# One attention step spread over one more engine: 1+e and the squares on GpSimd

## The chip, the cores and the metric

The kernel runs on the 8 cores of one Trainium2 chip. Each core computes one element of the batch, so the cores share nothing but the chip: core b gets x[b] and p[:, b] and the whole set of weights. The metric is the device time of the slowest core in microseconds. Five engines of a core matter here: TensorE (PE) for matrix products, VectorE (DVE), ScalarE (ACT), GpSimd (POOL), and SyncE (SP), which only issues DMAs.

## The reference, cut to what matters

Layer 0 is a pooling mixer, layer 1 is attention; both end in a residual add and a gated embedding add. What the change touches is the attention and what prepares it:

```python
k_sh = rms_norm(split_heads(k_all), k_norm)       # 16 heads of 64, over the head's 64 values
q = rms_norm(split_heads(q), b_q_norm[j])
logits = einsum('bhtd,bhsd->bhts', q, k) * 64**-0.5
mask = s_idx < t_idx
log_keep = where(mask, log_sigmoid(-logits), 0.0)
later = cumsum(log_keep, reverse=True) - log_keep
a = where(mask, exp(log_sigmoid(logits) + later), 0.0)
o = a @ v
x = x + (o * silu(z)) @ b_w_out
x = x + (p[i] @ ple_w[i]) * sigmoid(x @ ple_gate_w[i])
```

So each weight of a query on a key is beta times the product of (1 - beta) over all keys between the two, with beta = sigmoid(logit).

## The kernel before, in words

All activations stand transposed: 128 channels on the partitions, time on the free axis. The residual stream x stays in SBUF in f32 through the whole kernel (`xT`, 4 time tiles of 512 by 8 channel blocks). PE, DVE, ACT, POOL and SP each have their program in a function of their own (`pe_program`, `dve_program` and so on), written out by hand; an engine runs its list in order, and semaphores (`e.wait_ge(name, count)`) tie the lists together.

**Stages.** From 0 to about 318 us layer 0 runs; meanwhile POOL scales the weights of layer 1 by the norm gains (`pool_scale`, L389) and SP sends them to DRAM in bf16. After that the K, Q and V of the first channel block are computed, then the attention loop runs from 350 to about 1089 us, and the rest of layer 1 (output product, embedding add, stores) ends at 1195 us.

**The loop.** There are 160 steps: 8 channel blocks c (two heads each) by 20 steps. A step takes 512 queries (tile qt) by 256 keys (tile sk), from the latest keys to the first. Even and odd keys are separate products, so that two neighbouring keys are merged before the running product over keys. 32 of the 160 steps lie on the diagonal and work on half of the columns (lo = 256). In step n:

- PE: `pe_qk` (L630, masks L634) writes the logits of the even keys (par 0), later of the odd keys (par 1), into the same two PSUM banks. `pe_tri` (L647) and `pe_comp` (L655) accumulate the running sum in banks 2 and 3. `pe_av` (L672) multiplies the weights with V, odd keys (par 1) and even keys (par 0), into bank 4.
- ACT: `act_e` (L872) takes exp of both sets of logits, E0 and E1. `act_sp` (L883) takes ln of the merged product. `act_g` (L898) takes exp of minus the running sum.
- DVE: `dve_u` (L1108) makes U = 1 + E0, `dve_p` (L1114) makes P = (1 + E1) * U in place of E1, `dve_as` (L1124) and `dve_ae` (L1130) make the odd and even weights in bf16.

**Takes.** While block c is in the loop, the K, Q, V and Z of block c + 1 are computed between the steps: `pe_take` (L577, L581) spreads 8 or 32 matmuls over the three slots (`pe_fill`) of one step, or two steps for V. Such a group is a take. For K and Q, ACT squares it from PSUM (`act_pass1`, L836), one matmul (`pe_stat`, L597) sums the squares over the head, ACT takes ln and exp of -0.5 times that (L851, L857), and DVE multiplies PSUM by gain and root (`dve_take`, L1101). For Z, ACT makes 1/(1+exp(-z)) in three passes (L832, L843, L857) and DVE multiplies (L1095). V goes out in two DVE operations (L1072, L1083). The takes use PSUM banks 5 to 7 in turn. In the loop there are 56 takes of K or Q, 32 of Z and 28 of V. `dve_y1` (L1137) multiplies a finished output tile with its gate.

**POOL and SP in the loop.** POOL computes nothing between 318 and 1096 us; it issues four DMAs for the weights and embeddings of the tail. SP issues the loads of the next block's weights. In the last block there are no takes; 16 of the 32 output products (`pe_out1`, L616, and `dve_out1`, L1142) fill the slots from step 146 on.

Of the kernel before, what the change touches and what calls it, by code (L numbers as in the profile page):

```python
# [56 lines left out]
act_at, stat_at = {}, {}  # L57
for _i, (_c, _nm, _t) in enumerate(TAKES):
    if _nm != 'v':
        act_at[_i] = len(act_at)  # L60
    if _nm in 'kq':
        stat_at[_i] = len(stat_at)
# [7 lines left out]
FIRST_STAT = max(t for t in stat_at if t < N0)  # L70

# [59 lines left out]
def stat_bank(t):  # L131
    return 5 + stat_at[t] % 3 if t < N0 else 5 + (t + 2) % 3
# [6 lines left out]
def build_program(nc):  # L139
# [20 lines left out]
    wscr = {nm: nc.dram_tensor(f"wscr_{nm}", [NC_, 128, NC_, 128], BF16, kind="Internal").ap() for nm in 'kqvz'}  # L160

# [61 lines left out]

    Wout1 = xh1[:, 0:4, :].rearrange("p a (b n) -> p (a b) n", b=2)
# [70 lines left out]
    def sp_program():  # L295
# [34 lines left out]
    def pool_program():  # L330
# [70 lines left out]
    def pe_program():  # L401
# [45 lines left out]
        e.wait_ge(v_f, N0 - 2)  # L447
        pe_qk(e, 0, 0)
        for n in range(NT + 2):
# [6 lines left out]
            t, _, _ = fill_step(n - 1)  # L456
# [130 lines left out]

    def pe_stat(e, t):
        e.wait_ge(a_f1, act_at[t] + 1)
        if t < N0:  # L590

# [3 lines left out]
        else:  # L595
            e.wait_ge(v_f, t)
# [24 lines left out]
    def pe_qk(e, n, par):  # L621
# [4 lines left out]
        if n % NS == 0 and par == 0:  # L626
            e.wait_ge(v_f, max(ready(c, 'k'), ready(c, 'q')))
# [10 lines left out]
    def pe_tri(e, n):  # L638
# [4 lines left out]
        else:  # L643
            e.wait_ge(v_f, N0)
# [13 lines left out]
    def pe_av(e, n, par):  # L658
        c, qt, sk, j, lo = step_info(n)
        if par == 1:  # L660
# [4 lines left out]
            if n % NS == 0:  # L665
                e.wait_ge(v_f, ready(c, 'v'))
# [10 lines left out]
    def act_program():  # L677
# [48 lines left out]
        for n in range(NT + 2):  # L726
            t_done, _, _ = fill_step(n - 2)
# [86 lines left out]
    def act_sg(e, layer, tt, n):  # L814
# [6 lines left out]
        else:  # L821
            e.wait_ge(v_f, len(TAKES))
# [15 lines left out]
    def act_pass2(e, t):
        c, nm, tt = TAKES[t]
        a = act_at[t]  # L840
        if nm == 'z':
            e.wait_ge(a_f1, a + 1)
            e.activation(out=lnv[a % 2][:], in_=lnv[a % 2][:], func=AF.Ln, bias=1.0).then_inc(a_f2, 1)  # L843
        else:
            e.wait_ge(p_st, stat_at[t] + 1)
            if a >= 2:
                e.wait_ge(v_f, take_before(t, 2))
            else:

# [3 lines left out]
    def act_pass3(e, t):
        c, nm, tt = TAKES[t]
        a = act_at[t]
        e.wait_ge(a_f2, a + 1)
        e.activation(out=lnv[a % 2][:], in_=lnv[a % 2][:], func=AF.Exp, scale=-1.0 if nm == 'z' else -0.5).then_inc(a_f3, 1)  # L857

    def take_before(t, back):

        return next(s for s in act_at if act_at[s] == act_at[t] - back) + 1
# [39 lines left out]
    def dve_program():  # L901
# [49 lines left out]
        for n in range(NT + 4):  # L951
            if 1 <= n <= NT:
                dve_p(e, n - 1)
            if 2 <= n < NT + 2:
                dve_as(e, n - 2)
            if n >= 3 and SEQ[(n - 3) % NS][1] == 0 and n - 3 < NT:
                dve_y1(e, n - 3)
            t, _, _ = fill_step(n - 2)
            if t in act_at:
                dve_take(e, t)  # L960
# [113 lines left out]

    def dve_take(e, t):
        c, nm, tt = TAKES[t]
        b = take_bank(t)
        if nm == 'v':

            e.wait_ge(v_vo, 4 * c + tt + 1)  # L1080
            v4 = ps[:, b, :].rearrange("p (k two n) -> p k two n", two=2, n=128)
            dst = Vt2[c % 2][:, 4 * tt:4 * tt + 4, :].rearrange("p (k two) n -> p k two n", two=2)
            e.tensor_tensor(dst[:, :, 0, :], v4[:, :, 0, :], dst[:, :, 1, :], ALU.subtract).then_inc(v_f, 1)  # L1083
            return
        a = act_at[t]
# [46 lines left out]
    def dve_y1(e, n):  # L1132
# [95 lines left out]
```

## Time and profile before

| | |
|---|---|
| three runs | 1193.18, 1195.21, 1267.72 us; median 1195.21 |
| the profiled execution, slowest core (core 4) | span 1194.8 us; cores 1185.9 to 1194.8 us |
| busy over the span | PE 1054.0 us, DVE 939.5, ACT 872.9, POOL 179.5 |
| granted clock of TensorE, mean | 0.985 of 2.4 GHz |

The page gives each engine's busy time and the share of the span; the views by stretch, by line and in order of time, from which the rows below come, break that down. A core's span runs from its first to its last instruction. A group of instructions has one row: its busy time, the mean duration of one, and the idle time of its engine just before them.

### The profile page before, as it was taken

What the parts mean: (1) busy time and instruction counts of PE and PEld (TensorE: products, weight loads), DVE (VectorE), ACT (ScalarE), POOL (GpSimd) and SP (SyncE); (2) the same over time, 40 slices, a digit from 0 to 9 for tenths busy, and PEclk for the clock granted to TensorE, in tenths of its full rate; (3) what the DMA queues carried; (4) which work ended last, traced back from release to release, by engine and by line L of the source; (5) the groups of instructions that cost most, each with busy time, mean ns of one, the idle gap of its engine ahead of it and who ended that gap; (6) DMA issues with size and microseconds to landing.
All of it is one profiled execution on the core that took longest, in us unless ns stands there. A gap on an engine that the chain in (4) does not pass through costs nothing.

```text
span 1194.8 us, 21855 instructions; the slowest of 8 cores (1185.9 to 1194.8 us)
## 1 busy us (share of the span) xinstructions
PE 1054.0 (88%) x5781; PEld 439.3 (37%) x5888; DVE 939.5 (79%) x1212; ACT 872.9 (73%) x1211; POOL 179.5 (15%) x224
## 2 busy tenths in 40 slices
PE   4879999998989988889889889889889887999997
PEld 1324434443444323333333333333333332333443
DVE  3666877433559999999999999999999999896332
ACT  2343322357659999999999999999999998895222
POOL 2004555376400000000000000000000000002335
PEclk9989999999989999999999999999999998899999
DMA  8996666741000010000000000000000006301223
GB/s 158 206 241 155 157 158 154 176 109 18 1 28 1 19 27 10 2 20 18 1 19 18 2 19 10 10 18 10 10 19 10 2 1 106 63 1 45 75 76 115
DMA packets 67334, 68.36 MB, mean 57 GB/s; under 512 B 38672, under 2 KB 55056, under 8 KB 66320
## 3 DMA queue, kind: packets, MB, share of 16 engines
q1 hardware_dynamic: 63040, 44.06, 14.1%
q0 software_dynamic: 3744, 22.55, 10.1%
q8 instruction: 54, 0.88, 0.3%
q14 instruction: 64, 0.52, 0.2%
q10 hardware_dynamic: 432, 0.35, 0.1%
HBM read 66.41 MB, written 16.78 MB: 70 GB/s over the span
## 4 chain that ended last, share of the span: by engine, by line
PE 56%; ACT 18%; issue 13%; DVE 7%; DMA 4%; POOL 1%; ACTq 1%; DVEq 0%; another core or an unknown queue 0%; SPq 0%; POOLq 0%
PE ps L552 8%; ACT E L872 8%; PE ps L506 8%; PE ps L581 7%; PE ps L630 6%; PE ps L647 5%; PE ps L672 5%; ACT spb L883 3%; PE ps L532 3%; PE ps L616 3%; PE ps L634 3%; DMA Win<-a_w_in 3%; ACT lnv L857 2%; PE ps L549 2%; PE ps L577 2%
## 5 line engine op out<-in xcount | busy, mean ns | idle before, releaser
L872 ACT ACTIVATE E<-ps 128x1024 f32<-128x1024 f32 (+1 forms) x320 | 307.2, 960 | 24.6 <-PE ps L634 19.3
L1114 DVE SCALAR_TENSOR_TENSOR E<-E,U 128x1024 f32<-128x1024 f32 (+1 forms) x160 | 178.6, 1116 | 17.4 <-ACT E L872 4.9
L883 ACT ACTIVATE spb<-E 128x1024 bf16<-128x1024 f32 (+1 forms) x160 | 159.9, 999 | 6.5 <-DVE E L1114 5.8
L630 PE MATMUL ps<-QT,KT 64*128 64x512 bf16 (+1 forms) x640 | 119.9, 366 | 47.7 <-ACT E L872 40.9
L506 PE MATMUL ps<-xh,Win 128*128 128x512 bf16 x502 | 121.7, 395 | 13.5 <-DVE xh L988 9.4
L672 PE MATMUL ps<-ab,Vt 128*64 128x512 bf16 (+1 forms) x704 | 124.3, 365 | 1.0 <-DVE ab L1130 0.7
L647 PE MATMUL ps<-spb,cstb 128*128 128x256 bf16 (+1 forms) x377 | 87.5, 326 | 29.8 <-ACT spb L883 20.3
L1108 DVE TENSOR_SCALAR U<-E 128x1024 f32<-128x1024 f32 (+1 forms) x160 | 101.3, 633 | 2.8 <-ACT E L872 2.8
L366 POOL DMA_DIRECT2D xh<-b_w_out x1 | 0.6, 570 | 676.0 <-PE ps L581 676.0
L389 POOL TENSOR_SCALAR wsb<-wst,vecs_sb 128x256 bf16<-128x256 f32 x128 | 79.8, 627 | 138.9 <-DMA wst<-w_kv 102.8
L1124 DVE SCALAR_TENSOR_TENSOR ab<-E,gb_y 128x1024 bf16<-128x1024 f32 x67 | 82.0, 1224 | 9.1 <-ACT gb_y L898 6.0
L630 PEld LDWEIGHTS ps<-QT,KT 64*128 64x128 bf16 x640 | 35.9, 93 | 138.0 <-issue 132.9
L577 PE MATMUL ps<-wsl_v,xh 128*128 128x128 bf16 x1024 | 83.6, 220 | 1.2 <-ACT lnv L851 1.2
L1124 DVE SCALAR_TENSOR_TENSOR ab<-E,gb 128x1024 bf16<-128x1024 f32 (+1 forms) x80 | 80.5, 1007 | 5.2 <-ACT gb L898 2.9
L506 PEld LDWEIGHTS ps<-xh,Win 128*128 128x128 bf16 x512 | 51.1, 100 | 82.7 <-issue 27.9
L1130 DVE TENSOR_TENSOR ab<-E,gb_y 128x1024 bf16<-128x1024 f32 x67 | 81.5, 1216 | 0.0
L1130 DVE TENSOR_TENSOR ab<-E,gb 128x1024 bf16<-128x1024 f32 (+1 forms) x80 | 80.2, 1002 | 0.0
L785 ACT ACTIVATE ubuf<-ps 128x512 f32<-128x512 f32 x32 | 19.1, 597 | 79.8 <-PE ps L506 63.2
L898 ACT ACTIVATE gb_y<-ps 128x1024 f32<-128x1024 f32 x67 | 69.9, 1043 | 7.5 <-PE ps L647 5.9
L577 PEld LDWEIGHTS ps<-wsl_v,xh 128*128 128x128 bf16 x1024 | 64.4, 98 | 26.9 <-issue 17.0
L655 PE MATMUL ps<-spb,cstb 128*128 128x512 bf16 (+1 forms) x249 | 68.6, 355 | 3.6 <-ACT gb_y L898 2.1
L581 PE MATMUL ps<-xh,wsl_k 128*128 128x512 bf16 x240 | 67.7, 386 | 4.3 <-DVE QT L1101 2.3
(102 smaller groups left out, 1741.2 us busy)
## 6 DMA issues: line engine op xcount, KB each, us to landing
wst<-w_kv SPq DMA_DIRECT2D x64, 128.0 KB, 3.7
wst<-b_w_in SPq DMA_DIRECT2D x64, 128.0 KB, 3.2
outT<-xT_sb SPq DMA_DIRECT2D x32, 256.0 KB, 2.5
xT_sb<-xT POOLq DMA_DIRECT2D x3, 2048.0 KB, 53.7
Win<-a_w_in POOLq DMA_DIRECT2D x8, 512.0 KB, 20.2
xT_sb<-xT SPq DMA_DIRECT2D x4, 512.0 KB, 9.9
Wout<-a_w_out POOLq DMA_DIRECT2D x1, 2048.0 KB, 47.4
Wgate<-ple_gate_w POOLq DMA_DIRECT2D x1, 2048.0 KB, 76.2
```

Source lines behind the costliest of these rows:

```text
L506: ins = e.matmul(ps[:, k % 4, :], Win[:, c, kc, z, :], xh[:, kc, :], start=(kc == 0), stop=(kc == NC_ - 1))
L577: ins = e.matmul(ps[:, b, bk * 128:(bk + 1) * 128], xh1[:, kc, v_keys(4 * tt + bk)], wsl['v'][:, kc, :], start=(kc == 0), stop=(kc == NC_ ...
L581: ins = e.matmul(ps[:, b, :], wsl[nm][:, kc, :], xh1[:, kc, tt * TT:(tt + 1) * TT], start=(kc == 0), stop=(kc == NC_ - 1))
L630: ins = e.matmul(ps[:, h, lo:TT], KT2[c % 2][p0:p0 + 64, sk * 256 + par:sk * 256 + 256:2], QT2[c % 2][p0:p0 + 64, qt * TT + lo:(qt + 1) * ...
L647: ins = e.matmul(ps[:, 2 + h, a:b], tri, spb[n % 2][:, h, a:b], start=(j == 1), stop=True, skip_group_check=True)
L672: ins = e.matmul(ps[p0:p0 + 64, 4, a:b], Vt2[c % 2][:, 2 * sk + par, p0:p0 + 64], ab[par][:, h, a:b], start=(j == 1 and par == 1), stop=(s ...
L872: e.activation(out=dst[:, :, lo:TT], in_=ps[:, 0:2, lo:TT], func=AF.Exp).then_inc(a_e, 1)
L883: e.activation(out=spb[n % 2][:, :, lo:TT], in_=E1[n % 2][:, :, lo:TT], func=AF.Ln).then_inc(a_sp, 1)
L1108: e.tensor_scalar(U0[:, :, lo:TT], E0[n % 3][:, :, lo:TT], 1.0, 1.0, ALU.add, ALU.mult).then_inc(v_u, 1)
L1114: e.scalar_tensor_tensor(E1[n % 2][:, :, lo:TT], E1[n % 2][:, :, lo:TT], 1.0, U0[:, :, lo:TT], ALU.add, ALU.mult).then_inc(v_p, 1)
L1124: e.scalar_tensor_tensor(ab[1][:, :, lo:TT], E1[n % 2][:, :, lo:TT], -1.0, gbuf(n)[:, :, lo:TT], ALU.add, ALU.mult).then_inc(v_as, 1)
L1130: e.tensor_tensor(ab[0][:, :, lo:TT], E0[n % 3][:, :, lo:TT], gbuf(n)[:, :, lo:TT], ALU.mult).then_inc(v_ae, 1)
```

## The change

- `dve_u` goes; `pool_u` does the same operation, with the same operands, on POOL. U has two buffers (U0, U1) in turn, and P waits for POOL's semaphore `g_u` in place of the engine's own.
- For K and Q takes in the loop, `act_pass1` goes. DVE copies the take from PSUM to SBUF in f32 (`dve_raw`), POOL multiplies the copy by itself into `sqk` (`pool_square`), the sum over the head goes into the take's own bank, and the final multiplication reads the copy in place of PSUM. The root comes one step later than before (`fill_step(n - 3)` in place of `n - 2`).
- Z's passes get functions and buffers (`zl`) of their own and another place in ACT's list.
- The new buffers (U1, two `raw`, two `zl`) lie over the last 6 of the 32 tiles of x. SP writes these tiles (1.5 MB) to DRAM after layer 0 and reads them back after the last use of the buffers, ahead of output product 26.
- PE does the product with V for the even keys right behind that for the odd keys, ahead of the logits of the next step's even keys. On DVE `dve_ae` comes right behind `dve_as`.
- The semaphore of all takes, `v_f`, is split in three (`v_kq`, `v_v`, `v_z`).
- POOL issues its four DMAs for the tail at steps 141 and 144 of its own loop.

```diff
     def pool_program():
...
+        for n in range(NT):
+            if n == (NC_ - 1) * NS + 1:
+                e.wait_ge(p_f, len(TAKES))
+                e.dma_start(out=Wout1, in_=bwout_d).then_inc(d_wout1, 16)
+                e.dma_start(out=Wgate1, in_=gate_d[1]).then_inc(d_wgate1, 16)
...
+            pool_u(e, n)
+            t, _, _ = fill_step(n - 1)
+            if t in stat_at:
+                pool_square(e, t)
...
+    def pool_u(e, n):
+        lo = step_info(n)[4]
+        e.wait_ge(a_e, 2 * n + 1)
+        if n >= 2:
+            e.wait_ge(v_p, n - 1)
+        if n == 1:
+            e.wait_ge(d_xs, 16)
+            e.wait_ge(v_xh, 2 * NC_ * NTT)
+        e.tensor_scalar(U2[n % 2][:, :, lo:TT], E0[n % 3][:, :, lo:TT], 1.0, 1.0, ALU.add, ALU.mult).then_inc(g_u, 1)
+
+    def pool_square(e, t):
+        r = raw[stat_at[t] % 2]
+        e.wait_ge(v_raw, stat_at[t] - stat_at[FIRST_STAT])
+        e.wait_ge(p_st, stat_at[t])
+        e.tensor_tensor(sqk[:], r[:], r[:], ALU.mult).then_inc(g_sq, 1)
     def sp_program():
...
+        e.wait_ge(g_xadd, 32)
+        e.dma_start(out=xscr, in_=x_end).then_inc(d_xs, 16)
...
+        e.wait_ge(v_p, NT)
+        e.wait_ge(v_z, len(gate_at))
+        e.wait_ge(v_kq, len(stat_at))
+        e.dma_start(out=x_end, in_=xscr).then_inc(d_xr, 16)
     def pe_program():
...
-            t, _, _ = fill_step(n - 1)
+            t, _, _ = fill_step(n - 2)
             if t in stat_at:
                 pe_stat(e, t)
             if 1 <= n <= NT:
                 pe_tri(e, n - 1)
             if n >= 2:
                 pe_av(e, n - 2, 1)
+            if n >= 2:
+                pe_av(e, n - 2, 0)
             if n + 1 < NT:
                 pe_qk(e, n + 1, 0)
-            if n >= 2:
-                pe_av(e, n - 2, 0)
             pe_fill(e, n, 2)
     def dve_program():
...
             if 2 <= n < NT + 2:
                 dve_as(e, n - 2)
+            if 2 <= n < NT + 2:
+                dve_ae(e, n - 2)
...
+            t, _, _ = fill_step(n - 3)
+            if t in stat_at:
+                dve_take(e, t)
+            t, _, _ = fill_step(n - 1)
+            if t in stat_at:
+                dve_raw(e, t)
...
-            if n < NT:
-                dve_u(e, n)
...
+    def dve_raw(e, t):
+        r = raw[stat_at[t] % 2]
+        e.wait_ge(p_f, t + 1)
...
+        e.tensor_copy(r[:], ps[:, take_bank(t), :]).then_inc(v_raw, 1)
...
+        src = ps[:, b, :] if t < N0 else raw[a % 2][:]
-        e.scalar_tensor_tensor(dst[:, cols], ps[:, b, :], gain, lnv[a % 2][:], ALU.mult, ALU.mult).then_inc(v_f, 1)
+        e.scalar_tensor_tensor(dst[:, cols], src, gain, lnv[a % 2][:], ALU.mult, ALU.mult).then_inc(v_kq, 1)
     def dve_p(e, n):
         lo = step_info(n)[4]
         e.wait_ge(a_e, 2 * n + 2)
-        e.wait_ge(v_u, n + 1)
+        e.wait_ge(g_u, n + 1)
```

ACT's list of one step, before and after:

```diff
             if n >= 2:
                 act_g(e, n - 2)
-            if t_done in act_at:
-                act_pass3(e, t_done)
             if n < NT:
                 act_e(e, n, 0)
-            if t in act_at:
-                act_pass1(e, t)
+            if t in gate_at:
+                act_gate1(e, t)
+            if t_root in stat_at:
+                act_pass3(e, t_root)
             if 1 <= n <= NT:
                 act_sp(e, n - 1)
+            if t_done in gate_at:
+                act_gate3(e, t_done)
             if n < NT:
                 act_e(e, n, 1)
-            if t in act_at:
-                act_pass2(e, t)
+            if t_done in stat_at:
+                act_pass2(e, t_done)
+            if t in gate_at:
+                act_gate2(e, t)
```

## Rows read from the trace of the kernel before

**Rows 1.** Busy time by stretch, the loop: each engine's, then PEclk, DMA share, GB/s

```profile
350.00:1089.00 739.00, 653.26 (x3944) 261.15 (x4013) 701.13 (x829) 693.30 (x912) 2.16 (x4) 0.99 0.08 17
```

**Rows 2.** Groups by line and form, DVE, 360 to 1095 us

```profile
L1114 DVE SCALAR_TENSOR_TENSOR E<-E,U 128x1024 f32<-128x1024 f32 x127 | 155.2, 1222 | 9.8 <-ACT E L872 0.2 <-DVE U L1108 0.2
L1108 DVE TENSOR_SCALAR U<-E 128x1024 f32<-128x1024 f32 x127 | 87.2, 686 | 0.0
...
L1137 DVE TENSOR_TENSOR y<-ps,y 128x512 bf16<-128x512 f32 x32 | 21.9, 684 | 0.1
...
L1095 DVE TENSOR_TENSOR y<-ps,lnv 128x512 bf16<-128x512 f32 x31 | 21.2, 684 | 0.0
L1101 DVE SCALAR_TENSOR_TENSOR QT<-ps,qgain,lnv 128x512 bf16<-128x512 f32 x28 | 20.9, 745 | 0.0
...
L1108 DVE TENSOR_SCALAR U<-E 128x512 f32<-128x512 f32 x31 | 13.0, 420 | 0.0
L1083 DVE TENSOR_TENSOR Vt<-ps,Vt 128x256 bf16<-128x256 f32 x28 | 11.7, 418 | 0.0
L1072 DVE CAST Vt<-ps 128x256 bf16<-128x256 f32 x28 | 11.7, 417 | 0.0
```

**Rows 3.** The same view, ACT

```profile
L836 ACT ACTIVATE sqk<-ps 128x512 bf16<-128x512 f32 x55 | 34.6, 629 | 0.8
```

**Rows 4.** DVE in order of time, one step: start, us, what

```profile
701.48 0.68 DVE L1095 TENSOR_TENSOR y<-ps,lnv 128x512 bf16<-128x512 f32 x1
702.08 1.22 DVE L1130 TENSOR_TENSOR ab<-E,gb 128x1024 bf16<-128x1024 f32 x1
703.21 0.69 DVE L1108 TENSOR_SCALAR U<-E 128x1024 f32<-128x1024 f32 x1
704.04 1.23 DVE L1114 SCALAR_TENSOR_TENSOR E<-E,U 128x1024 f32<-128x1024 f32 x1
```

**Rows 5.** Single lines, POOL: ns min/median/max, first and last start us

```profile
L389 POOL TENSOR_SCALAR wsb<-wst,vecs_sb x128: 471/482/1395, 67.2 to 274.4; 128x256 bf16<-128x256 f32 x128
```

**Rows 6.** POOL's TENSOR_TENSOR in the tail, and its smallest TENSOR_SCALAR and MEMSET

```profile
L398 POOL TENSOR_TENSOR xT_sb<-xT_sb,U x32: 1257/1266/1272, 1096.5 to 1191.3; 128x512 f32<-128x512 f32 x32
...
L348 POOL TENSOR_SCALAR qgain<-vecs_sb x1: 351/351/351, 19.7 to 19.7; 128x1 f32<-128x1 f32 x1
...
L1216 POOL MEMSET const-float32-1.0<- 128x1 f32 x1 | 0.1, 99 | 0.0
```

**Rows 7.** DVE in order of time at 283 us

```profile
282.92 0.68 DVE L994 TENSOR_TENSOR xh<-xT_sb,lnv 128x512 bf16<-128x512 f32 x1
```

**Rows 8.** POOL at the same time

```profile
283.21 1.52 POOL L398 TENSOR_TENSOR xT_sb<-xT_sb,ubuf 128x512 f32<-128x512 f32 x1 [1.26 <-DVE ubuf L1061]
```

**Rows 9.** Core 2, DVE in order of time, and this line's durations on core 4

```profile
188.89 0.94 DVE L1021 SCALAR_TENSOR_TENSOR pooled<-sAB,ubuf 128x512 bf16<-128x512 f32 x1 [0.18 <-DVE sAB L1013]
...
L1021 DVE SCALAR_TENSOR_TENSOR pooled<-sAB,ubuf x32: 691/693/855, 28.8 to 212.9; 128x512 bf16<-128x512 f32 x32
```

**Rows 10.** Core 2, POOL at the same time

```profile
188.81 0.48 POOL L389 TENSOR_SCALAR wsb<-wst,vecs_sb 128x256 bf16<-128x256 f32 x1 [1.46 <-DMA wst<-w_kv]
```

**Rows 11.** Busy time by stretch around the end of the takes, columns as in Rows 1

```profile
980.00:1000.00 20.00, 16.09 (x92) 5.66 (x91) 19.46 (x23) 19.14 (x25) 1.10 (x2) 1.00 0.20 34
1000.00:1010.00 10.00, 6.33 (x42) 2.38 (x42) 9.10 (x12) 7.97 (x11) 1.06 (x2) 0.96 1.03 165
1010.00:1020.00 10.00, 8.35 (x32) 2.21 (x33) 9.53 (x12) 8.64 (x10) 0.00 (x0) 0.50 0.96 171
```

**Rows 12.** In order of time: where x's last tiles are free, first written over, needed again

```profile
316.48 1.52 POOL L398 TENSOR_TENSOR xT_sb<-xT_sb,ubuf 128x512 f32<-128x512 f32 x1 [0.85 <-DVE ubuf L1061]
...
355.30 0.69 DVE L1108 TENSOR_SCALAR U<-E 128x1024 f32<-128x1024 f32 x1 [2.08 <-ACT E L872]
...
1144.70 0.69 DVE L1142 TENSOR_TENSOR xT_sb<-ps,xT_sb 128x512 f32<-128x512 f32 x1 [1.03 <-PE ps L616]
```

**Rows 13.** A transfer of 2 MB from DRAM beside the loop: KB, us to landing

```profile
xh<-b_w_out POOLq DMA_DIRECT2D x1, 2048.0 KB, 16.5
```

More of the change, by code:

```diff
@@ L55 @@
 take_at = {k: i for i, k in enumerate(TAKES)}
-act_at, stat_at = {}, {}
+act_at, stat_at, gate_at, v_at = {}, {}, {}, {}
 for _i, (_c, _nm, _t) in enumerate(TAKES):
+    if _nm == 'z':
+        gate_at[_i] = len(gate_at)
+    if _nm == 'v':
+        v_at[_i] = len(v_at)
     if _nm != 'v':
@@ L131, in stat_bank @@
 def stat_bank(t):
-    return 5 + stat_at[t] % 3 if t < N0 else 5 + (t + 2) % 3
+    return 5 + stat_at[t] % 3 if t < N0 else take_bank(t)
 def o1_bank(k):
@@ L222, in build_program @@
     assert max(a0[0], a1[0]) <= SB_END, (a0[0], a1[0])
+    ax = [SB_BASE + (NTT * NC_ - SPILL) * TT * 4]
+    U1 = sb("U1", [128, 2, TT], F32, ax)
+    raw = [sb(f"raw{i}", [128, TT], F32, ax) for i in range(2)]
+    zl = [sb(f"zl{i}", [128, TT], F32, ax) for i in range(2)]
+    assert ax[0] == SB_BASE + NTT * NC_ * TT * 4
+    U2 = [U0, U1]
+    x_end = xT[:].rearrange("p a b n -> p (a b n)")[:, (NTT * NC_ - SPILL) * TT:]
     Wout1 = xh1[:, 0:4, :].rearrange("p a (b n) -> p (a b) n", b=2)
@@ L586, in v_keys, with pe_taken @@
         return slice((b // 2) * 256 + b % 2, (b // 2 + 1) * 256, 2)
+    def pe_taken(e, t):
+        if t in stat_at:
+            e.wait_ge(v_kq, stat_at[t] + 1)
+        elif t in v_at:
+            e.wait_ge(v_v, v_at[t] + 1)
+        else:
+            e.wait_ge(v_z, gate_at[t] + 1)
     def pe_stat(e, t):
-        e.wait_ge(a_f1, act_at[t] + 1)
         if t < N0:
+            e.wait_ge(a_f1, stat_at[t] + 1)
             e.wait_ge(a_ln, 2 * NTT - 1)
@@ L626, in pe_qk @@
         if n % NS == 0 and par == 0:
-            e.wait_ge(v_f, max(ready(c, 'k'), ready(c, 'q')))
+            e.wait_ge(v_kq, 2 * NTT * (c + 1))
         for h in range(2):
@@ L665, in pe_av @@
             if n % NS == 0:
-                e.wait_ge(v_f, ready(c, 'v'))
+                e.wait_ge(v_v, NTT * (c + 1))
         else:
@@ L853, in act_pass3 @@
[L853 to L861, printed above, removed]
+        if stat_at[t] >= 1:
+            e.wait_ge(p_st, stat_at[t])
+        e.activation(out=sqk[:], in_=ps[:, take_bank(t), :], func=AF.Square).then_inc(a_f1, 1)
@@ new lines, in act_pass2, with act_pass3, act_gate1 @@
+    def act_pass2(e, t):
+        a = stat_at[t]
+        e.wait_ge(p_st, a + 1)
+        if a >= 2:
+            e.wait_ge(v_kq, a - 1)
+        else:
+            e.wait_ge(v_xh, NC_ * (NTT + a + 1))
+        e.activation(out=lnv[a % 2][:], in_=ps[:, stat_bank(t), :], func=AF.Ln, bias=EPS).then_inc(a_f2, 1)
+    def act_pass3(e, t):
+        a = stat_at[t]
+        e.wait_ge(a_f2, a + 1)
+        e.activation(out=lnv[a % 2][:], in_=lnv[a % 2][:], func=AF.Exp, scale=-0.5).then_inc(a_f3, 1)
+    def act_gate1(e, t):
+        k = gate_at[t]
+        e.wait_ge(p_f, t + 1)
+        if k >= 2:
+            e.wait_ge(v_z, k - 1)
+        else:
+            e.wait_ge(d_xs, 16)
+            e.wait_ge(v_xh, 2 * NC_ * NTT)
+        e.activation(out=zl[k % 2][:], in_=ps[:, take_bank(t), :], func=AF.Exp, scale=-1.0).then_inc(a_z1, 1)
@@ L863, in act_e, with act_gate2, act_gate3 @@
+    def act_gate2(e, t):
+        k = gate_at[t]
+        e.wait_ge(a_z1, k + 1)
+        e.activation(out=zl[k % 2][:], in_=zl[k % 2][:], func=AF.Ln, bias=1.0).then_inc(a_z2, 1)
+    def act_gate3(e, t):
+        k = gate_at[t]
+        e.wait_ge(a_z2, k + 1)
+        e.activation(out=zl[k % 2][:], in_=zl[k % 2][:], func=AF.Exp, scale=-1.0).then_inc(a_z3, 1)
     def act_e(e, n, par):
@@ L963, in dve_program @@
                 dve_vo(e, t)
-            if 2 <= n < NT + 2:
-                dve_ae(e, n - 2)
-            if n < NT:
-                dve_u(e, n)
+            t, _, _ = fill_step(n - 3)
+            if t in stat_at:
+                dve_take(e, t)
+            t, _, _ = fill_step(n - 1)
+            if t in stat_at:
+                dve_raw(e, t)
+            t, _, _ = fill_step(n - 2)
+            if t in gate_at:
+                dve_take(e, t)
+            t = v_taken(n - 1)
             if t is not None:
```

94 lines of the change are left out of this document (40 added, 54 removed).

## The prediction

> **What bounds the kernel now.** I read the busy time by stretch first. The loop takes 739 us of the 1194.8, and in it DVE is busy 701.1 us and ACT 693.3 [rows 1]. Both lists are practically full; PE's 653.3 us holds modelled ends, so it has more air than that says. POOL is empty. The reader is to see that there are two bounds 8 us apart: work taken from DVE alone would gain almost nothing, and the change takes from both. Next come the groups of DVE and ACT in the loop [rows 2, 3], which give the count and price of what goes, then DVE in order of time [rows 4]: records overlap there by 0.09 us (702.08 + 1.22 against 703.21), so in a full list a 128x1024 operation costs 1.13 us, one on 128x512 from PSUM 0.60 (701.48 to 702.08), and U costs 0.83 (703.21 to 704.04), because P waits for it. Last I looked at what POOL and DVE do to each other where they run together today, in layer 0 [rows 5 to 10]. That decides the case.
>
> **What goes.** DVE loses U: 128 full ones at 0.83 = 106 us, 32 diagonal ones at 0.42 plus the same 0.14 of waiting = 18 us, together 124 us [rows 2, 4]. ACT loses 56 squares of 0.63 = 35 us [rows 3]. If nothing else happened, DVE's list would fall to 739 - 124 = 615 us and ACT's to 739 - 35 = 704, idle time of today included.
>
> **What comes on DVE.** 56 copies of 128x512 from PSUM (`dve_raw`). No such copy is in the trace; the cast of half the columns records 0.42 us, the products from PSUM 0.68 [rows 2]. I take the latter's step of 0.60: 34 us (23 with the cast's price, 40 if it stalls a little). The final product of a K or Q take has one input in SBUF now and two afterwards; its own duration I leave at 0.75. DVE's list: 615 + 34 = 649 us.
>
> **What comes on POOL.** A square is a TENSOR_TENSOR of 128x512, which takes 1.27 us alone [rows 6]. U is a TENSOR_SCALAR of 128x1024; the nearest row has 256 columns in 0.48 us [rows 5]. A straight line through that and the 0.35 us of the same operation on one column [rows 6] gives 0.88 us for 1024 columns; four times 0.48 gives 1.93, the other end. Between slopes of 0.51 ns a column and 1.50 (which a fixed part of 0.10 us, as in the smallest memset [rows 6], would mean) I take 1.0: U = 1.25 us, and 0.74 on the diagonal. By the Trainium skill's "GPSIMD Engine Reference" (Performance versus the Vector engine) a body of up to two operations runs at 1.03 cycles an element, 0.86 ns; U would be 1.14 us and the sum below some 15 us lower. POOL alone is no bound: 128 x 1.25 + 32 x 0.74 + 56 x 1.27 = 255 us of 739.
>
> **What they do to each other.** At 282.92 DVE starts a product with two inputs in SBUF and ends it at 283.60. POOL's add starts at 283.21 and takes 1.52 us instead of 1.27 [rows 6 to 8]. So POOL stood still under DVE, apart from 0.13 us of its own start. The other way round, on core 2, POOL runs from 188.81 to 189.29; DVE's operation with two inputs in SBUF starts at 188.89 and takes 0.94 us instead of 0.69 [rows 9, 10]: it waited until POOL was done, apart from 0.15 us. The Trainium skill states this in "SBUF — State Buffer" (Who interferes with whom): a DVE instruction with two SBUF inputs and a GpSimd instruction that reads SBUF exclude each other for their whole length; the traces agree with 0.25 us each way, though they show DVE waiting behind short POOL operations only. In the loop `dve_p`, `dve_as` and `dve_ae` all read two tiles of SBUF, back to back, 3 x 1.13 = 3.4 us of a step of 4.6. POOL's operations therefore push themselves between them. One such insertion delays DVE by POOL's duration less 0.13, less 0.15, plus the 0.09 by which DVE's records overlap, so less 0.2: 1.05 us for a full U, 0.54 for a diagonal one, 1.07 for a square. Sum: 128 x 1.05 + 32 x 0.54 + 56 x 1.07 = 134 + 17 + 60 = 211 us. This is paid unless POOL meets a DVE operation that reads PSUM. Those are the copies, the Z and V takes, the output gating and products, near 100 us of the list [rows 2]. But U(n) becomes ready when E0(n) is done, while DVE is in `dve_p` to `dve_ae`, and the square becomes ready at the end of the copy, just as the next P begins. So I count only 25 us as hidden.
>
> **Sum.** 649 + 211 - 25 = 835 us in place of 739: +96. The saving of 90 us on DVE is bought back twice over; ACT falls to 658 us busy and waits.
>
> **Edits priced at nothing.** Even-key products before the next logits: in the new order they wait for `dve_ae`, whose end now lies 3.4 us into DVE's step, or 4.5 with a U wedged in ahead; products, logits and E0 (1.04) fit into the rest of a step of about 5.2 us, and E0 late only delays U. If DVE weren't the bound, that order would be the next thing to be late. Storing x's last tiles: free at 318.0, overwritten from 355.3 [rows 12], 37 us for 1.5 MB when 2 MB arrive in 16.5 beside the loop [rows 13]; reading back: between the last P, near the loop's end at 1089, and output product 26 at 1144.7 [rows 12], over 50 us. On SP's queue nothing is due between the store and the first load, or between the reload and the first output. POOL's tail loads now come behind U(140) and U(143); a step later at most, 5 us, ahead of step 146, and without any cover 5 us. ACT's new order and the split semaphore move waits that DVE's list covers.
>
> The profiled execution (1194.8) and the median of the runs (1195.2) are the same thing here: 1195 + 96 = 1291, say **1290 us**. Its own range is 1235 to 1345: U between 1.05 and 1.5 us is 26 us less to 33 more, and hidden time between nothing and 50.
>
> **Rivals.**
> - No real exclusion (faster). DVE has 649 us, ACT 704; ACT is the bound and the loop takes 704: 1160 us. For it: DVE was never seen to wait more than 0.25 us, and if a waiting DVE went first in the middle of a POOL operation, only POOL would pay, which has time. Against it: at 188.89 DVE did wait for the whole rest. Chance 0.09.
> - Exclusion, but short and well placed. U of 0.88 (0.61 diagonal) costs 128 x 0.68 + 32 x 0.41 + 60 = 160 us; if half of it falls under PSUM work, the loop is 649 + 80 = 729: 1185 us. It decides when U starts after `dve_ae` in most steps. Chance 0.10.
> - Long U, 1.93 us (0.96 diagonal): 128 x 1.73 + 32 x 0.76 + 60 = 306 us; 649 + 306 = 955: 1411 us, less what hides. Chance 0.09.
> - TensorE's clock. A step with a K or Q take becomes 3.4 + 1.05 + 0.67 + 0.60 + 1.07 = 6.8 us, in which PE has 4.1 us [rows 1], 60%. In 1000 to 1010 PE was busy 63% and the granted clock fell to half (1.2 GHz), for the next 10 us; at 80% it stayed at 2.4 GHz [rows 11]. At half clock those 4.1 us are up to 8.2; in the 56 steps that is up to 1.4 us each, 78 us, on top: 1370 us. Against it: 8 matmuls of filling in nearly every step. Chance 0.10.
>
> **How the numbers follow.** Forecast 0.62, the rivals 0.09, 0.10, 0.09 and 0.10. Two per cent (24 us) is about what a measurement tells from no change. Faster by more: the first rival, 0.09. Within: the second, 0.10. Slower: the rest, 0.81. The range of 8 in 10 leaves out the first rival, part of the second and the top of the third: 1190 to 1395.
>
> **What would show it.** Right: `dve_p`, `dve_as` and `dve_ae` with a mean well over 1.22 us (together about 1.6 us more a step, of blocked time that counts as busy), POOL's squares over 1.27, DVE over 90% busy in a loop of about 835 us, ACT under 80%. The removed 124 us and 35 us: L1108 and L836 gone from the loop. Wrong: `dve_p` still at 1.22 with POOL active at the same time, and ACT over 95% busy (first rival); U far from 1.25 us; granted clock below 0.95 over the loop. A wait for the store or reload of x at step 1 or at product 26 would break the zero for those.

## The result, and the profile after

The changed kernel takes **1275.3 us** (median; 1273.6 to 1276.2), the kernel before 1195.4 in the same runs. The ratio is 1.068, its 95% interval 1.066 to 1.069: slower by 80 us. Ratios here and below leave out executions in a slower state, in which the cores of a die show a lower granted clock, like the one of 1267.7 us of the kernel before. Forecast were 1290 us and a range from 1190 to 1395. The slowest core of the profiled execution spans 1275.2 us against 1194.8, so its 80.4 us are the case.

Where they went is seen in the busy time by stretch. The columns are those of [rows 1]; the stretch is the attention loop, which ends with the last `dve_ae`, at 1169.5 us.

```profile
350.00:1169.50 819.50, 652.73 (x4011) 271.19 (x4009) 786.85 (x726) 678.48 (x855) 329.94 (x220) 0.97 0.07 17
```

Against [rows 1] the loop is 80.5 us longer: all of the difference lies here. DVE's busy time grew by 86 us though 160 operations left it and only 56 copies came; ACT is down to 83% of the stretch and PE to 80%. DVE is busy 96% and is the only bound now. What it is busy with, by line and form; first `dve_as` and `dve_ae` in the kernel before (`dve_p` is in [rows 2]; `gb`, `gb_y` are buffers in turn):

```profile
L1124 DVE SCALAR_TENSOR_TENSOR ab<-E,gb_y 128x1024 bf16<-128x1024 f32 x67 | 82.0, 1224 | 9.1 <-ACT gb_y L898 6.0 <-DVE E L1114 1.4
L1130 DVE TENSOR_TENSOR ab<-E,gb_y 128x1024 bf16<-128x1024 f32 x67 | 81.5, 1216 | 0.0
...
L1130 DVE TENSOR_TENSOR ab<-E,gb 128x512 bf16<-128x512 f32 x32 | 21.8, 681 | 0.0
```

And in the changed kernel (`dve_p` is L1190, `dve_as` L1200, `dve_ae` L1206, the final product of a K or Q take L1184):

```profile
L1190 DVE SCALAR_TENSOR_TENSOR E<-E,U 128x1024 f32<-128x1024 f32 x127 | 160.7, 1265 | 4.3 <-ACT E L938 3.3 <-issue 0.4 <-POOL U L419 0.4
L1206 DVE TENSOR_TENSOR ab<-E,gb_y 128x1024 bf16<-128x1024 f32 x67 | 121.6, 1815 | 0.0
L1200 DVE SCALAR_TENSOR_TENSOR ab<-E,gb_y 128x1024 bf16<-128x1024 f32 x67 | 108.4, 1617 | 10.3 <-ACT gb_y L964 8.8 <-DVE E L1190 1.3
L1206 DVE TENSOR_TENSOR ab<-E,gb 128x1024 bf16<-128x1024 f32 x48 | 85.0, 1770 | 0.0
L1200 DVE SCALAR_TENSOR_TENSOR ab<-E,gb 128x1024 bf16<-128x1024 f32 x48 | 76.0, 1583 | 2.3 <-DVE E L1190 1.5 <-ACT gb L964 0.8
...
L1206 DVE TENSOR_TENSOR ab<-E,gb 128x512 bf16<-128x512 f32 x31 | 35.4, 1142 | 0.0
...
L1184 DVE SCALAR_TENSOR_TENSOR QT<-raw,qgain,lnv 128x512 bf16<-128x512 f32 x28 | 23.4, 834 | 0.0
```

The reader is to see that the same operations on the same sizes last longer: 1.22 us before, 1.6 to 1.8 now. A blocked DVE operation counts as busy, so waiting for POOL does not show as idle time, and no view of waits names it. The excess, count times mean less the mean of before (1222 to 1224 ns for `dve_as` and 1216 for `dve_ae`, full forms), is 67 x 0.60 + 48 x 0.55 for `dve_ae` and 67 x 0.39 + 48 x 0.36 for `dve_as`. With the other forms of these lines, `dve_p` (6 us) and the final products of the K and Q takes (5 us) it is 147 us.

One full step in order of time, first DVE, then POOL:

```profile
755.35 1.22 DVE L1200 SCALAR_TENSOR_TENSOR ab<-E,gb_y 128x1024 bf16<-128x1024 f32 x1
756.48 2.06 DVE L1206 TENSOR_TENSOR ab<-E,gb_y 128x1024 bf16<-128x1024 f32 x1
758.46 1.21 DVE L1190 SCALAR_TENSOR_TENSOR E<-E,U 128x1024 f32<-128x1024 f32 x1
```

```profile
755.71 1.76 POOL L419 TENSOR_SCALAR U<-E 128x1024 f32<-128x1024 f32 x1 [3.34 <-ACT E L938]
```

U starts under `dve_as`, stands still until that ends (it takes 1.76 us, and 1.04 alone), and is done at 757.47. `dve_ae` starts at 756.48 and takes 2.06 us in place of 1.22: it ran its own course after U. What POOL's two operations take in general:

```profile
L419 POOL TENSOR_SCALAR U<-E x160: 617/1508/2017, 349.5 to 1159.3; 128x1024 f32<-128x1024 f32 x128, 128x512 f32<-128x512 f32 x32
...
L425 POOL TENSOR_TENSOR sqk<-raw x56: 1037/1821/1928, 359.8 to 1042.9; 128x512 bf16<-128x512 f32 x56
```

The square's minimum, 1.04 us, is its time alone; its median is 0.78 us above that, so most squares stood behind a DVE operation too.

### The profile page after: what moved, and what is told of

Same layout as the page of the kernel before. It is cut to its first block, busy times and chain, and to the rows that moved or that the text cites. A ratio compares the mean times of both kernels' runs of the same rounds, so it can differ in the third digit from the quotient of the medians.

```text
span 1275.2 us, 22030 instructions; the slowest of 8 cores (1264.7 to 1275.2 us)
## 1 busy us (share of the span) xinstructions
PE 1058.0 (83%) x5888; PEld 449.9 (35%) x5888; DVE 1025.3 (80%) x1108; ACT 858.8 (67%) x1155; POOL 506.3 (40%) x440
## 4 chain that ended last, share of the span: by engine, by line
PE 34%; DVE 31%; issue 20%; ACT 9%; DMA 3%; POOL 1%; DVEq 1%; ACTq 0%; SPq 0%; POOLq 0%
DVE ab L1206 13%; PE ps L600 7%; PE ps L554 7%; DVE ab L1200 7%; DVE E L1190 4%; PE ps L580 3%; ACT E L938 3%; PE ps L629 3%; PE ps L672 3%; DMA Win<-a_w_in 3%; PE ps L686 2%; PE ps L729 2%; PE ps L597 2%; ACT spb L949 1%; PE ps L690 1%
## 5 line engine op out<-in xcount | busy, mean ns | idle before, releaser
L419 POOL TENSOR_SCALAR U<-E 128x1024 f32<-128x1024 f32 (+1 forms) x160 | 240.8, 1505 | 393.8 <-ACT E L938 391.1
L938 ACT ACTIVATE E<-ps 128x1024 f32<-128x1024 f32 (+1 forms) x320 | 300.7, 940 | 110.6 <-PE ps L690 48.0
L729 PE MATMUL ps<-ab,Vt 128*64 128x512 bf16 (+1 forms) x704 | 113.6, 358 | 99.3 <-DVE ab L1206 86.0
L1190 DVE SCALAR_TENSOR_TENSOR E<-E,U 128x1024 f32<-128x1024 f32 (+1 forms) x160 | 184.3, 1152 | 13.2 <-ACT E L938 12.2
L425 POOL TENSOR_TENSOR sqk<-raw 128x512 bf16<-128x512 f32 x56 | 88.7, 1584 | 119.7 <-DVE raw L1154 119.7
L1206 DVE TENSOR_TENSOR ab<-E,gb_y 128x1024 bf16<-128x1024 f32 x67 | 121.6, 1815 | 0.0
L1206 DVE TENSOR_TENSOR ab<-E,gb 128x1024 bf16<-128x1024 f32 (+1 forms) x80 | 121.5, 1518 | 0.0
L704 PE MATMUL ps<-spb,cstb 128*128 128x256 bf16 (+1 forms) x384 | 89.7, 329 | 37.9 <-ACT spb L949 35.5
L1200 DVE SCALAR_TENSOR_TENSOR ab<-E,gb_y 128x1024 bf16<-128x1024 f32 x67 | 108.4, 1617 | 10.3 <-ACT gb_y L964 8.8
L1200 DVE SCALAR_TENSOR_TENSOR ab<-E,gb 128x1024 bf16<-128x1024 f32 (+1 forms) x80 | 101.1, 1263 | 2.3 <-DVE E L1190 1.5
L729 PEld LDWEIGHTS ps<-ab,Vt 128*64 128x64 bf16 x704 | 38.5, 108 | 182.4 <-issue 182.1
L629 PE MATMUL ps<-xh,wsl_q 128*128 128x512 bf16 x256 | 72.3, 391 | 0.0
```

What stands on the lines that cost most here:

```text
L419: e.tensor_scalar(U2[n % 2][:, :, lo:TT], E0[n % 3][:, :, lo:TT], 1.0, 1.0, ALU.add, ALU.mult).then_inc(g_u, 1)
L629: ins = e.matmul(ps[:, b, :], wsl[nm][:, kc, :], xh1[:, kc, tt * TT:(tt + 1) * TT], start=(kc == 0), stop=(kc == NC_ - 1))
L704: ins = e.matmul(ps[:, 2 + h, a:b], tri, spb[n % 2][:, h, a:b], start=(j == 1), stop=True, skip_group_check=True)
L729: ins = e.matmul(ps[p0:p0 + 64, 4, a:b], Vt2[c % 2][:, 2 * sk + par, p0:p0 + 64], ab[par][:, h, a:b], start=(j == 1 and par == 1), stop=(s ...
L938: e.activation(out=dst[:, :, lo:TT], in_=ps[:, 0:2, lo:TT], func=AF.Exp).then_inc(a_e, 1)
L1200: e.scalar_tensor_tensor(ab[1][:, :, lo:TT], E1[n % 2][:, :, lo:TT], -1.0, gbuf(n)[:, :, lo:TT], ALU.add, ALU.mult).then_inc(v_as, 1)
```

## The experiments

Two theories stood against each other: A, POOL and DVE's two-input operations exclude each other; B, the new orders and the longer way of U and of the squares cost the time. All kernels ran beside the kernel before, whose median there was 1194 to 1195 us.

**POOL reads, and POOL only writes, with nobody waiting.** The kernel before with one more POOL operation a step, into a buffer of its own; its first step only fills:

```diff
+        e.wait_ge(a_e, 2 * n + 1)
...
+        e.tensor_scalar(U1[:, :, lo:TT], U1[:, :, lo:TT], 1.0, 1.0, ALU.mult, ALU.mult).then_inc(g_u, 1)   # dummy_read
+        e.memset(U1[:, :, lo:TT], 1.0).then_inc(g_u, 1)                                                    # dummy_write
```

> The kernel before, order and all of DVE's work untouched, plus one idle-handed POOL operation a step: it multiplies a buffer of its own (128x1024 f32, half on the diagonal) by 1, in place, once E0 is there; nobody waits for it. The buffer lies over x's last tiles, which are stored and reloaded as in after; step 0 only fills it. Theory A: each operation holds DVE for its duration less 0.2 us, with 1.05 and 0.62 us alone as in after: 128 x 0.84 + 32 x 0.42 = 121 us, less some 20 that falls under DVE's PSUM work: 1295 us (1270 to 1315), and DVE's three two-input operations have means well over 1.22 us. Theory B: 1195 us, as no order and no wait is changed.

> As the run with the multiplying POOL operation, but POOL only fills its buffer with ones (a memset of the same columns): it writes SBUF and reads none. Theory A in its narrow form (two-input DVE operations and POOL exclude each other on the read side only): those stay at 1.22 us, and only U on DVE, which reads SBUF at two elements a cycle, may block: 1195 to 1215 us. Theory A in its wide form (any POOL access to SBUF excludes them): as the reading one, 1270 to 1315 us. Theory B: 1195 us.

Measured: reading 1251.1 us, ratio 1.048 (1.046 to 1.051), +57 us. Writing 1193.4 us, 1.000 (0.999 to 1.002). Groups of the reading kernel, 360 to 1050 us, then its POOL line:

```profile
L1160 DVE TENSOR_TENSOR ab<-E,gb_y 128x1024 bf16<-128x1024 f32 x67 | 103.1, 1538 | 0.0
L1154 DVE SCALAR_TENSOR_TENSOR ab<-E,gb_y 128x1024 bf16<-128x1024 f32 x67 | 91.0, 1358 | 3.6 <-DVE E L1144 2.4 <-ACT gb_y L928 1.2
```

```profile
L408 POOL TENSOR_SCALAR U<-U x159: 617/1045/1910, 355.1 to 1132.8; 128x1024 f32<-128x1024 f32 x128, 128x512 f32<-128x512 f32 x31
```

And of the writing kernel:

```profile
L405 POOL MEMSET U<- 128x1024 f32 x121 | 115.1, 952 | 449.4 <-ACT E L899 449.4
...
L1151 DVE SCALAR_TENSOR_TENSOR ab<-E,gb_y 128x1024 bf16<-128x1024 f32 x67 | 82.0, 1224 | 9.1 <-ACT gb_y L925 6.0 <-DVE E L1141 1.4
L1157 DVE TENSOR_TENSOR ab<-E,gb_y 128x1024 bf16<-128x1024 f32 x67 | 81.5, 1216 | 0.0
```

POOL is as active in both. Reading lengthens DVE's operations, writing leaves them at 1.224 and 1.216 us. Nothing waits for POOL here and no order is changed, so theory B has no part in these 57 us; and the store and reload of x, which both kernels have, cost nothing. Theory A's size was too high: 57 us, not 100. Expected had been 20 us of cover. Over its loop the two-input operations last 72 us longer in all than in the kernel before, of the 121 that 160 insertions would cost. In the old DVE order a take from PSUM often stands between `dve_as` and `dve_ae`, and 50 of the 128 full operations of POOL start under one; their median is POOL's time alone (1.045 us).

**The changed kernel without POOL's reads.**

```diff
-        e.tensor_scalar(U2[n % 2][:, :, lo:TT], E0[n % 3][:, :, lo:TT], 1.0, 1.0, ALU.add, ALU.mult).then_inc(g_u, 1)
+        e.memset(U2[n % 2][:, :, lo:TT], 2.0).then_inc(g_u, 1)        # u_write and both_write
...
-        e.tensor_tensor(sqk[:], r[:], r[:], ALU.mult).then_inc(g_sq, 1)
+        e.memset(sqk[:], 1.0).then_inc(g_sq, 1)                       # both_write alone
```

> The kernel after, with all its orders and waits, but POOL fills U with 2.0 (memset) in place of computing 1 + E0, so the factor 1 + e of the even keys is left out of the computation. Theory A, narrow form: DVE is freed of about 115 us of blocking by U; the squares keep theirs; DVE's list falls to about 700 us and ACT's to 704: 1165 us (1155 to 1185), faster than before. Wide form, or theory B (order and the longer way of U): 1265 to 1280 us, as after.

> The kernel after with all orders, copies and waits, but POOL fills both U (2.0) and the square (1.0) in place of reading for them, so the factor 1 + e of the even keys and the sums of squares of K and Q in the loop are left out of the computation. POOL then reads no SBUF in the loop. Theory A: against after (1275) and the run with U alone filled (1197), the 56 squares' blocking of 0.84 goes as well, at most 47 us, less what isn't on the path: 1160 to 1180 us, and all of DVE's two-input operations at 1.22 us. Theory B (what is left above 1160 is order and waits alone): 1190 to 1200 us.

These two kernels don't compute the reference: they leave out 1 + e, and the second the sums of squares too. Measured: U alone filled, 1197.2 us, 1.002 (1.001 to 1.004); both filled, 1160.8 us, 0.972 (0.970 to 0.974). The loop by stretch and one group of the latter:

```profile
350.00:1050.00 700.00, 618.68 (x3930) 258.48 (x3998) 640.38 (x722) 663.49 (x854) 170.12 (x220) 0.99 0.08 18
```

```profile
L1206 DVE TENSOR_TENSOR ab<-E,gb_y 128x1024 bf16<-128x1024 f32 x67 | 81.6, 1218 | 0.0
```

All of the orders, copies, waits and the longer ways are in this kernel, and it is 34 us faster than the one before, with ACT at 95% as the fuller engine. Only the fills are shorter than what they replace: 0.95 against 1.04 us for U, 0.53 against 1.04 for the square. So POOL's reads cost the changed kernel about 1275.3 - 1160.8 = 114.5 us: 78 by U and, once U is gone, 36 by the squares. That it is less than the 147 us of blocking fits ACT, which would hold the loop near there anyway; this is argued and not shown. The first of the two runs missed its figure of 1165 by 32 us. Its figure took the fuller list for the loop, but there DVE is busy 679 us of 741 and ACT 668, and the squares still lengthen DVE's operations by 35 us. The second fell within its range.

**One part back, the rest as in the changed kernel, and the other way round.** `u_on_dve` calls `dve_u` behind DVE's other work in place of `pool_u`; `u_only` is the kernel before with the new orders and `pool_u`, K and Q as before.

> The kernel after with U back on DVE behind its other work; copies and squares of K and Q stay on POOL's way, the order stays new. Theory A: 739 + 34 (copies) + 56 x 0.84 + 5 - 10 = 815 us of list, 1270 us (1250 to 1285), so no gain against after, as U costs DVE 0.83 either way. Theory B: ACT no longer waits for a late chain through POOL: 1200 to 1225 us.

> The kernel before with U on POOL (two buffers, store and reload of x's tiles) and the new order, but K and Q takes as before: squares on ACT from PSUM, no copy, no square on POOL. Theory A: DVE's list 739 - 124 + 121 - 15 hidden = 721 us, ACT's 739 with its idle time: 1180 to 1205 us, nearly all of the 80 us gone, so the K and Q part is the dear one: 0.60 us of copy and 0.84 of blocking for each of 56 squares, and 0.09 on the final product. Theory B (order, and U's way through a second engine): 1240 us or more.

Measured: 1256.6 us, 1.053 (1.051 to 1.055), and 1225.7 us, 1.027 (1.025 to 1.029). The first is within theory A's range. With U back on DVE the kernel is 19 us faster than changed: to let POOL make U cost DVE more than making it itself. The copies and squares, together with the new orders, make up the larger part, some 62 us over the kernel before. `u_only` hit neither figure. Its loop is not held by DVE, which is busy 660 of 767 us in it, but by waits, and those of the next kernel show the same.

**The orders alone.** `order_only` gives the kernel before both new orders, `pe_order` PE's alone, which the cut below shows; `qk_first` undoes it in the changed kernel:

```diff
             if n >= 2:
                 pe_av(e, n - 2, 1)
-            if n + 1 < NT:
-                pe_qk(e, n + 1, 0)
             if n >= 2:
                 pe_av(e, n - 2, 0)
+            if n + 1 < NT:
+                pe_qk(e, n + 1, 0)
```

> The kernel before, with only the order of after: the even-key product right behind the odd-key one on PE, and the even weights right behind the odd ones on DVE. Theory A (the cost of after is DVE blocked by POOL on shared SBUF access): no POOL work here, DVE's list keeps its length, so 1195 us within 8. Theory B (the cost comes from the new order: in after, ACT stands idle 106 us ahead of its exps and PE waits 86 us for the even weights): slower, 1225 to 1270 us.

> The kernel before with PE's order of after alone (even-key product ahead of the next logits), DVE's order as before. The trace of the run with both orders shows PE's sum-of-squares matmul waiting 24 us for the final products of K and Q takes, which the new DVE order puts behind the even weights. Theory C: that is the 18 us: here 1195 us within 5. Theory D: the 18 us are PE's order, the next logits held back by the even weights: 1207 to 1217 us.

> The kernel after with PE's old order: logits of the next step's even keys ahead of the even-key product. Theory A: DVE sets the pace, 1275 us within 6; ACT's idle time ahead of its exps moves but doesn't vanish. Theory B: ACT's waits for the logits (48 us behind the masks, 30 behind the products) go, 1230 to 1255 us.

Measured: 1211.9 us, 1.015 (1.013 to 1.018); 1202.0 us, 1.008 (1.006 to 1.010); 1282.0 us, 1.075 (1.073 to 1.077). The first lies between the figures of A and B, and the third misses theory A's by 1 us. Waits of `order_only`, 400 to 1050 us (us in total, times, longest):

```profile
PE ps L597 <- DVE KT L1101: 12.3, 12, 1.4
PE ps L597 <- DVE QT L1101: 11.3, 12, 1.1
```

In the old K and Q part, `pe_stat` may not write its bank before the take in front of it is out of it; the new DVE order puts that take behind `dve_ae`, and PE waits 24 us. In the kernel before the same line waits 1.4 us for DVE's K products. Neither theory C nor D holds by itself: PE's order costs 8 us of the 18, and the other 10 are left for DVE's, which did not run alone. In the changed kernel the sum goes into the take's own bank, one step later, so this wait is gone, and PE's new order is worth 7 us there: putting the old one back makes it slower. Theory B keeps a few microseconds of either sign.

**U on POOL and nothing else.**

```diff
             if 2 <= n < NT + 2:
                 dve_ae(e, n - 2)
-            if n < NT:
-                dve_u(e, n)
```

> The kernel before with U on POOL in two buffers (store and reload of x's tiles), and nothing else: DVE's and PE's orders and the K and Q takes as before. Theory A: DVE's list 739 - 124 + what is blocked; with take products from PSUM between its two-input operations, about half of the 121 us hides, as for the multiplying operation nobody waited for (57 us for 160): 739 - 124 + 57 = 672, so ACT's list (704 to 739) bounds: 1180 to 1200 us. If the late U matters more than DVE's time (P waits for POOL): 1210 us or more. The rest of the 1226 us of the run with U on POOL and the new order would be the order's.

Measured: 1196.6 us, 1.002 (1.001 to 1.003), within its range. Busy time by stretch, then DVE and POOL in order of time:

```profile
350.00:1050.00 700.00, 626.20 (x3845) 250.26 (x3845) 635.81 (x634) 658.62 (x876) 172.49 (x157) 0.99 0.08 18
```

```profile
699.23 1.22 DVE L1149 SCALAR_TENSOR_TENSOR ab<-E,gb 128x1024 bf16<-128x1024 f32 x1 [0.27 <-ACT gb L925]
700.37 0.68 DVE L1120 TENSOR_TENSOR y<-ps,lnv 128x512 bf16<-128x512 f32 x1
700.97 1.78 DVE L1155 TENSOR_TENSOR ab<-E,gb 128x1024 bf16<-128x1024 f32 x1
```

```profile
700.64 1.04 POOL L405 TENSOR_SCALAR U<-E 128x1024 f32<-128x1024 f32 x1 [4.17 <-ACT E L899]
```

U starts under an operation that reads PSUM, runs its 1.04 us without a stop, and `dve_ae` pays 0.56 us in place of 0.84. DVE falls to 91% here, ACT stays at 94%, and nothing is gained: the case of two bounds close together. Against `u_only` it is 29 us faster, and that is the orders' part of the latter. It is not blocking: over the loop the two-input operations last 64 us longer here than in the kernel before, and only 47 us longer in `u_only`, where `dve_ae` stands right behind `dve_as`. There 90 of the 160 U's start under `dve_ae`, and what often comes next reads PSUM. One such place in `u_only`, DVE, then POOL:

```profile
709.62 1.22 DVE L1155 TENSOR_TENSOR ab<-E,gb_y 128x1024 bf16<-128x1024 f32 x1
710.76 0.75 DVE L1126 SCALAR_TENSOR_TENSOR QT<-ps,qgain,lnv 128x512 bf16<-128x512 f32 x1
```

```profile
709.89 1.86 POOL L405 TENSOR_SCALAR U<-E 128x1024 f32<-128x1024 f32 x1 [3.60 <-ACT E L899]
```

U waits for the end of `dve_ae` and then runs under the K or Q product; DVE pays nothing. In the changed kernel 118 of the 160 U's start under `dve_as` instead, with `dve_ae` right behind it.

**Two attempts to beat both.** ACT is to lose its squares with no square on POOL: DVE copies to bf16 and squares the copy, in `sq_dve` from `u_old`, in `sq_dve2` from the changed kernel with `dve_ae` behind the copies and PE's old order. The cut is from `sq_dve`:

```diff
+        e.tensor_copy(rawb[:], ps[:, take_bank(t), :]).then_inc(v_raw, 1)
+        e.wait_ge(v_raw, k)
+        e.tensor_tensor(sqk[:], rawb[:], rawb[:], ALU.mult).then_inc(v_sqk, 1)
```

> An attempt at a kernel that beats both: the kernel before with U on POOL (1197 us as it stands, where ACT is busy 94% and DVE 91%), and ACT freed of the 56 squares of K and Q without any square on POOL: DVE copies the take to bf16 (0.60 us) and squares the copy (bf16 in and out, 0.35 to 0.60 us). The copy and the square stand between the odd and the even weights, where the trace of u_old shows U running free under PSUM reads. Lists: DVE 672 + 56 x 0.95 = 725 us, ACT 704: 1180 to 1190 us. Rival: the sum over the head, which stays in its old place, now waits for DVE's list in place of ACT's, and holds up PE's running sum: 1200 us or more.

> The same aim from the kernel after: its later sum over the head and later root stay, PE's order is the old one, the copies are in bf16 (three buffers), the square is DVE's, behind the even weights; the copies, V's first half and the output gating stand between the odd and the even weights. POOL does U alone. Lists: DVE 649 + 56 x 0.40 + half of U's 121 us = 732, ACT 704: 1180 to 1195 us. Rival: U meets two-input operations as often as in after (13% hidden): DVE 649 + 22 + 105 = 776 us, 1225 us or more.

Measured: 1233.2 us, 1.032 (1.029 to 1.034), and 1232.2 us, 1.031 (1.029 to 1.032). Both miss. Waits of the first, 400 to 1050 us:

```profile
PE ps L630 <- DVE sqk L1118: 49.3, 51, 1.9
ACT lnv L884 <- PE ps L630: 43.9, 51, 1.5
```

The rival of its expectation came true: the sum over the head waits for DVE's square in nearly every K or Q step, and ACT waits behind it. In the second kernel that wait is gone, but the rival of its own expectation came true: U meets two-input operations again.

```profile
L416 POOL TENSOR_SCALAR U<-E 128x1024 f32<-128x1024 f32 x115 | 180.0, 1565 | 399.3 <-ACT E L935 360.6 <-DVE E L1190 38.8
...
L1206 DVE TENSOR_TENSOR ab<-E,gb_y 128x1024 bf16<-128x1024 f32 x67 | 108.0, 1611 | 0.0
```

DVE is busy 97% of that loop. No kernel that computes all of the reference was faster than the one before.

## Why the prediction was right

The sign, the place and the mechanism came out as argued; several terms of the sum were off. The net insertions were 39 us too high; U's own time on DVE and idle time left out of the sum took back 9 and 14 us, and that 1275 lies so near 1290 is partly luck.

- **Exclusion** (+186 us net expected, 147 found). Shown twice over: by the reading and the writing operation that nobody waits for, and by the changed kernel without POOL's reads. DVE waits for a whole POOL operation of 1.04 us; the trace of before had shown waits of 0.25 us. The Trainium skill's "SBUF — State Buffer" (Who interferes with whom) calls the shared port pair an exclusive lock. By that rule a blocked DVE operation waits out the rest of POOL's, and the trace agrees: 2.06 against 1.22 us. The price of an insertion, POOL's duration less 0.2 us, held: 1.04 less 0.2 is 0.84, and `dve_ae` grew by 2.06 - 1.22 = 0.84.
- **U's and the square's durations**: mis-sized. U is 1.04 us (1.25 expected), 0.62 on the diagonal (0.74), the square 1.04 (1.27). For the square I had used an addition of two different tiles [rows 6]. With the true sizes the insertions are 128 x 0.84 + 32 x 0.42 + 56 x 0.84 = 168 us, not 211. The estimate of 1.14 us for U, from the 1.03 cycles an element in the Trainium skill's "GPSIMD Engine Reference" (Performance versus the Vector engine), was nearer to the 1.04 measured than my middle between two slopes.
- **Hidden part**: 25 us expected, 168 - 147 = 21 found. It depends on what DVE does next where U starts: in `u_old` 57 of U's 121 us hide, in `u_only` 74.
- **What leaves DVE**: 124 us, mis-sized. The 0.83 us for U were read from one step, where P comes next. Behind 40 of the 128 full U's of the kernel before stands an operation from PSUM, which starts 0.60 us after U:

```profile
712.96 0.69 DVE L1108 TENSOR_SCALAR U<-E 128x1024 f32<-128x1024 f32 x1
713.56 0.42 DVE L1083 TENSOR_TENSOR Vt<-ps,Vt 128x256 bf16<-128x256 f32 x1
```

  The mean step of a full U is 0.75 us and of a diagonal one 0.62, so some 115 us left. With that and the measured 147 the sum gives 739 - 115 + 34 + 147 = 805 us, and the loop has 819.5. DVE's idle time fell only from 739.0 - 701.1 = 37.9 to 819.5 - 786.9 = 32.6 us, though 17 us of it had stood between U and P before: other waits took their place. What brought these, no run separates.
- **Copies**: 0.60 a piece expected; they record 0.68 us, as the product they were priced by.
- **Orders priced at nothing**: not nothing, 8 and 10 us on the kernel before, -7 us for PE's in the changed one. I had looked at when `dve_ae` ends, and not at what waits for the K and Q takes that moved behind it; in the change that wait was removed at the same time.
- **ACT**: 658 us busy expected, 678 measured, so 83% and not under 80%. The squares are gone, but its records overlap by 102 us in the full list of before and by 60 us in the emptier one, so its busy time fell by less than their 35 us. It is not the bound here.
- **The blocked time a step**, named as a sign, was to be about 1.6 us. The sum itself had 211 / 160 = 1.3, and 147 / 160 = 0.9 were measured.
- **Store and reload of x**: nothing, as said; 5.7 and 6.6 us to landing for 1.5 MB, and nothing waits for either.
- **The rivals.** No exclusion: excluded as a fact, but its figure, 1160 us with ACT as the bound, is what the kernel without POOL's reads takes (1160.8). Exclusion short and well placed: U is shorter than I took it, but in this order only 21 of 168 us hide. A long U: excluded by 1.04 us. TensorE's clock: full steps with a copy did get longer, but to 5.3 us on average and not 6.8, as the insertions of one take spread over several steps. The loop's granted clock is 0.97 against 0.99; the half level appears in the stretch where the takes have ended, as in [rows 11]:

```profile
1060.00:1070.00 10.00, 8.45 (x42) 2.79 (x40) 9.90 (x9) 8.62 (x11) 3.27 (x2) 1.00 0.00 0
1070.00:1080.00 10.00, 5.99 (x32) 1.86 (x30) 8.99 (x10) 8.14 (x14) 3.00 (x4) 0.83 0.76 125
1080.00:1100.00 20.00, 16.25 (x66) 4.82 (x66) 14.86 (x15) 15.05 (x17) 6.83 (x7) 0.50 0.97 179
...
600.00:1000.00 400.00, 313.87 (x1983) 133.76 (x1981) 388.84 (x355) 332.03 (x420) 169.28 (x109) 0.98 0.04 11
```

With PE busy 78% over 600 to 1000 us the mean granted clock is 0.98, close to the upper level of 2.4 GHz; the fall to 1.2 GHz, which begins between 1070 and 1080 us with PE busy 60%, comes while the tail's weights are loaded, as the one at 1010 in the kernel before.

## What to carry to other kernels

Before moving work from VectorE to GpSimd, look at what is left on VectorE: if its operations read two tiles of SBUF back to back, each GpSimd operation that reads SBUF costs VectorE its own duration less some 0.2 us, and that is then its price in the sum, not zero. In these kernels a GpSimd operation was cheap where it wrote without reading, or where its turn came while VectorE read PSUM. Where it starts decides that, and the order of the other engines moves the start. Look for blocking in the mean durations of one form against the kernel before, as it is counted as busy time, and where two engines are equally full, ask of each edit what it takes from both.

## What was not expected of the hardware

- Filling 128x1024 of f32 on GpSimd takes 0.95 us, nearly as long as reading it and writing it back (1.04 us), but costs VectorE's two-input operations nothing. VectorE's one-input U is another matter: in the one place of `dummy_write` where a fill and a U start together, U takes 1.50 us in place of 0.69, on all eight cores:

```profile
351.65 1.50 DVE L1135 TENSOR_SCALAR U<-E 128x1024 f32<-128x1024 f32 x1 [1.29 <-ACT E L899]
351.65 0.95 POOL L405 MEMSET U<- 128x1024 f32 x1 [2.62 <-ACT E L899]
```

- A square of one tile of 128x512 takes GpSimd 1.04 us, an addition of two tiles of that size 1.27 [rows 6]. Whether the second tile or the operation makes the difference was not tried.
- VectorE's TENSOR_SCALAR from SBUF to SBUF (U, 0.68 us) waits for GpSimd too, where GpSimd's square runs: in `u_on_dve` its mean is 733 ns and its longest 1284:

```profile
L1195 DVE TENSOR_SCALAR U<-E x160: 414/684/1284, 348.3 to 1140.8; 128x1024 f32<-128x1024 f32 x128, 128x512 f32<-128x512 f32 x32
```
